# Four orders of a two-block transformer kernel rearranged: bias and mask on VectorE, banks freed and claimed at other places, the last feed-forward group by blocks, a norm moved into a loop

### Which function is being tuned?

```python
# layer 0, eight heads: top_k = 64 keys of each query, by an index score
bias = rel_bias[t5_bucket(sel - t[None, :, None])]
logits = q_b . k_sel * att_scale + bias
logits = where(valid, logits, -inf)
p = softmax(logits)                        ; y_a = p . v_sel
# the gated MLP beside it
y_b = gelu(u) * (w_s * mask . rms_norm(gelu(vg)) + b_s)
# feed-forward of layers 0 and 1
y = conv_b + conv_w[2] * h[t] + conv_w[1] * h[t-1] + conv_w[0] * h[t-2]    # h = x @ w_up
a, b = split(y)                            ; out = (silu(a) * b) @ w_down
# feed-forward of layers 2 and 3
out = (silu(gu[..., :2816]) * gu[..., 2816:]) @ w_down
# memory of layers 2 and 3
mkv = rms_norm_2(mem, norm_mem[i]) @ w_mem_kv[i]
# Forgetting attention
s = q . k * scale + F[t] - F[s]            # F = cumsum(log_sigmoid(f_logit + b))
```

### Which lines change?

- Eight-head attention: the table of one-hot rows is reversed, so that the bias comes out turned; VectorE adds bias (read with a negative stride) and mask for each pair of heads ahead of time (`placed`), and adds the sum to the logits out of PSUM; TensorE's matmuls for bias and mask, ScalarE's `bias_high` and VectorE's `bias_low` go. The exponential reads SBUF.
- Gated MLP: the two banks of the gate are emptied by the four additions; the four products follow later.
- Last feed-forward group: the second half of `up` goes to two banks, its gate is made block by block, and the final `down` begins with block 0 for both tiles of the first 512 columns. The conversion of one more weight unit is placed behind it.
- `take_rows` reads the bank before the weight conversion; the out projection claims its banks one by one.
- Memory norm: its high and low parts are made inside the feed-forward loop, two tiles a pass.
- Forgetting attention: the exponential and logarithm of the forget gate come behind the first pair's exponentials, the scan one step later.

```diff
-                for e in range(2):
-                    for part in (bias_high, bias_low):
-                        pe.matmul(o[e][:, c], anti_r[:, :], part[:, 2 * p + e, T - n:T], start=False, stop=False)
-            for e in range(2):
-                pe.matmul(o[e][:, 0:3 * P], ident_b[:, :], picked_b[:, :], start=False,
-                          stop=True).then_inc(bank_full[LOGIT_BANK[p % 2] + e], 1)
...
+        def placed(p):
+
+            dst = place_bias[p % 2]
+            for t in range(TT):
+                n = T if t else P
+                c = slice(P, 3 * P) if t else slice(0, P)
+                turned = bias[:, 2 * p:2 * p + 2, 0:n]
+                turned = bass.AP(turned.tensor, turned.offset + n - 1, [turned.ap[0], turned.ap[1], [-1, n]])
+                last = dve.tensor_tensor(dst[:, :, c], turned, unpicked[:, c].unsqueeze(1).broadcast_to([P, 2, n]), ALU.add)
+            last.then_inc(biased, 1)
...
-                dve.wait_ge(bias_split, 1)
-                dve.tensor_tensor(bias_low[:, :, :], bias[:, :, :], bias_high[:, :, :].bitcast(F), ALU.subtract).then_inc(bias_split, 1)
+                placed(0)
+                placed(1)
...
+                    dve.wait_ge(biased, p + 1)
                     for e in range(2):
-                        o, _ = full(("logits", 0, p, e))
+                        o, empty = full(("logits", 0, p, e))
+                        dve.tensor_tensor(ab_p[2 * (p % 2) + e][:, :], o[:, 0:3 * P], place_bias[p % 2][:, e, :],
+                                          ALU.add).then_inc(empty, 1)
...
-                        last = dve.tensor_tensor(y, o[:, q * T:(q + 1) * T].rearrange("p (n i) -> p n i", n=2), b, ALU.add)
-                        link(last)
-                        dve.tensor_tensor(y, y, ab_u[:, k, :].rearrange("p (n i) -> p n i", n=2), ALU.mult).then_inc(gm_full, 1)
-                    dve.wait_ge(gm_full, 2 * m + 2)
-                    dve.nop().then_inc(empty, 1)
+                        last = dve.tensor_tensor(ws[:, 2 * k:2 * k + 2, :], o[:, q * T:(q + 1) * T].rearrange("p (n i) -> p n i", n=2),
+                                                 b, ALU.add)
+                    last.then_inc(empty, 1)
...
         def take_rows(u, name, dst, n=256, func=ACT.Copy):
 
-            high(u + RING)
             o, empty = full(name)
             for t in range(TT):
                 last = act.activation(dst[:, t, :], o[:, t * n:(t + 1) * n], func, scale=rstd[:, t:t + 1])
             last.then_inc(empty, 1)
+            high(u + RING)
...
             def part(f, t, h, half=None, end=None):
+                if m == 0 and f == 0:
+                    accs.append(fill((("out", l), t, h), banks[2 * t + h])[1])
...
-        def finish(name, banks, part, after, turn_bank):
+        def finish(name, banks, part, after, turn_bank, second=None):
+            if second is not None:
+                for t in range(TT):
+                    part(0, t, 0)
+                second()
...
+                if final:
+                    pe.wait_ge(end_gate, l + 1)
+                else:
+                    gated()
...
+            def last_group(l, g, n):
+                low(base + 3 * g + 2)
+                scaled_up(0)
+                if l < 2:
+                    dve.wait_ge(conv_ready, 2 * n - 1 - l)
+                    taps(g, 0, up_a, conv_a, range(2)).then_inc(tap_ready, 1)
+                for j in range(2):
+                    if j == 0 and l < 2 or j == 1 and l >= 2:
+                        scaled_up(1)
+                    if l < 2:
+                        dve.wait_ge(end_conv, 2 * l + j + 1)
+                        link(taps(g, 1, up_b, conv_b2, (j,)))
+                    if j == 0:
+                        dve.wait_ge(silu_ready, n)
+                    b = conv_b2 if l < 2 else up_b
+                    link(dve.tensor_tensor(gated[:, j, :], silu_a[:, j, :], b[:, j, :], ALU.mult))
+                    link(dve.tensor_copy(g_high[g % 2][:, j, :], gated[:, j, :]))
+                    dve.tensor_tensor(g_low[g % 2][:, j, :], gated[:, j, :], g_high[g % 2][:, j, :].bitcast(F),
+                                      ALU.subtract).then_inc(gate_ready if j else end_gate, 1)
...
             with dve.Fori(0, PAIRS) as i:
                 group(2, i)
                 group(3, i)
+                if l in MEMORY_NORM:
+                    memory_low(MEMORY_NORM[l], MEM2 + KT * (l - 1), i)
...
-                if s == 0 and l == 2:
-                    act.wait_ge(f_parts, 1)
-                    link(act.activation(f_exp, f_abs, ACT.Exp))
-                    act.activation(f_ln, f_exp, ACT.Ln, bias=1.0).then_inc(f_expd, 1)
                 for j, (kind, p) in enumerate(PAIRS_OF_HEADS):
...
+                if s == 0 and l == 2:
+                    act.wait_ge(f_parts, 1)
+                    link(act.activation(f_exp, f_abs, ACT.Exp))
+                    act.activation(f_ln, f_exp, ACT.Ln, bias=1.0).then_inc(f_expd, 1)
```

More of the change, by code:

```diff
@@ L39 @@
 _at = 0
-for _name, _width in (("ident", 128), ("anti", 128), ("allowed", 384), ("onehot", REL),
+for _name, _width in (("ident", 128), ("allowed", 384), ("onehot", REL),
                       ("causal", 384), ("alibi", 384), ("rowsel", 14), ("tilestart", 256), ("levels", 7 * 64), ("diagonal", 128)):
@@ L155, in tensor_c @@
         return const[:, CONST[name][0]:CONST[name][1]]
-    ident, anti, alibi, causal, rowsel = (tensor_c(n) for n in ("ident", "anti", "alibi", "causal", "rowsel"))
+    ident, alibi, causal, rowsel = (tensor_c(n) for n in ("ident", "alibi", "causal", "rowsel"))
     psum = [nc.alloc_psum_tensor(f"bank{b}", [P, 512], F) for b in range(8)]
@@ L238, in build @@
     xt_loaded = [sem(f"xt_loaded{n}") for n in range(2)]
[L239 to L240 removed]
+    x_split, ik_loaded, late_loaded, conv_loaded, biased = (
+        sem(n) for n in ("x_split", "ik_loaded", "late_loaded", "conv_loaded", "biased"))
     hgrn_loaded, mem_loaded, fox_loaded, gain_loaded = sem("hgrn_loaded"), sem("mem_loaded"), sem("fox_loaded"), sem("gain_loaded")
@@ L577, in down @@
                 if final:
-                    finish(("down", l), (4, 5, 6, 7), part, after, 0)
+                    finish(("down", l), (4, 5, 6, 7), part, after, 0, gated)
                     f = FILLS[(("down", l), "end") if after == 2 else (("down", l), 1, 1)]
@@ L678, in out_unit @@
             wl = wlow[s][:, :].rearrange("p (f c) -> p f c", f=2)
[L679 to L682, removed]
             if l == 0 and m < 2:
@@ L752, in dsa_logits @@
                     r = slice(e * 64, (e + 1) * 64)
-                    pe.matmul(o[e][:, c], ab_q[r, p, t * P:(t + 1) * P], ab_k[r, p, 0:n], start=t == 0, stop=False)
-                for e in range(2):
-                    for part in (bias_high, bias_low):
-                        pe.matmul(o[e][:, c], anti_r[:, :], part[:, 2 * p + e, T - n:T], start=False, stop=False)
-            for e in range(2):
-                pe.matmul(o[e][:, 0:3 * P], ident_b[:, :], picked_b[:, :], start=False,
-                          stop=True).then_inc(bank_full[LOGIT_BANK[p % 2] + e], 1)
+                    last = pe.matmul(o[e][:, c], ab_q[r, p, t * P:(t + 1) * P], ab_k[r, p, 0:n], start=t == 0, stop=t == 1)
+                    if t:
+                        last.then_inc(bank_full[LOGIT_BANK[p % 2] + e], 1)
         def dsa_turned(p):
@@ L1059, in _ @@
         pool.wait_ge(rel_stored, 16)
-        pool.dma_start(bias[:, :, :], bass.AP(scratch.tensor, 0, [[1, P], [REL, A_HEADS], [1, T]])).then_inc(bias_loaded, 16)
+        pool.dma_start(bias[:, :, :], bass.AP(scratch.tensor, 1, [[1, P], [REL, A_HEADS], [1, T]])).then_inc(bias_loaded, 16)
         pool.wait_ge(x_done, 1)
@@ L1183, in group @@
                     for part, src, dst in ((0, up_a, conv_a), (1, up_b, conv_b2)):
+                        if part and g == GROUPS - 1:
+                            continue
                         if part:
-                            act.wait_ge(up_ready, 2 * n if i is None else i * 4 + 2 * n)
+                            act.wait_ge(up_ready, 2 * n - l if i is None else i * 4 + (2 * n - l))
                         for j in range(2):
@@ L1192, in group @@
                         last.then_inc(conv_ready, 1)
-                    act.wait_ge(tap_ready, 2 * n - 1 if i is None else i * 4 + (2 * n - 1))
+                    act.wait_ge(tap_ready, 2 * n - 1 - l if i is None else i * 4 + (2 * n - 1 - l))
                     act.activation(silu_a[:, :, :], conv_a[:, :, :], ACT.Silu).then_inc(silu_ready, 1)
+                    if g == GROUPS - 1:
+                        for j in range(2):
+                            c = FT + 2 * g + j
+                            act.wait_ge(end_up, 2 * l + j + 1)
+                            last = act.activation(conv_b2[:, j, :], up_b[:, j, :], ACT.Identity,
+                                                  bias=conv[:, l, 3, c:c + 1], scale=conv[:, l, 2, c:c + 1])
```

(102 more changed lines are left out.)

66 lines of the change are left out of this document (30 added, 36 removed).

### Where does the old version spend its time?

How to read it: one execution, slowest core, us unless ns; L and a number is a source line. 1 busy time by engine, 2 the same in 40 slices (tenths; PEclk the granted TensorE clock), 3 DMA queues, 4 the chain that set the end, 5 groups by cost and what they waited for, 6 DMA issues and landing times.

```text
span 1309.4 us, 21438 instructions
## 1 busy us (share of the span) xinstructions
PE 1279.9 (98%) x8154; PEld 1134.8 (87%) x8154; DVE 985.7 (75%) x1441; ACT 742.9 (57%) x1089; POOL 17.8 (1%) x34
## 2 busy tenths in 40 slices
PE   8999999999999999999999999999999999999998
PEld 7898888888899988788889787888889997888886
DVE  5785698888778777998887766866666665766665
ACT  5464565555778556755556555644446555644443
POOL 2000000000000001000000000000000000000000
PEclk9999999999999999999999999999999999999999
DMA  9553365555444347465546343655554544555551
GB/s 319 192 161 130 131 213 198 187 188 184 147 136 129 101 156 244 161 208 190 188 153 193 110 149 97 209 187 187 189 192 156 165 138 148 181 189 187 187 187 55
DMA packets 168919, 223.27 MB, mean 171 GB/s; under 512 B 5240, under 2 KB 150784, under 8 KB 168720
## 3 DMA queue, kind: packets, MB, share of 16 engines
q1 hardware_dynamic: 166480, 216.11, 50.2%
q0 software_dynamic: 1936, 5.54, 1.3%
q10 hardware_dynamic: 432, 0.64, 0.1%
HBM read 221.21 MB, written 1.06 MB: 170 GB/s over the span
## 4 chain that ended last, share of the span: by engine, by line
PE 86%; DVE 7%; ACT 4%; DMA 2%; issue 1%; DVEq 0%; ACTq 0%
PE bank L544 21%; PE bank L388 15%; PE bank L389 15%; PE bank L390 15%; PE bank L547 11%; DVE wlow L1552 2%; PE bank L872 2%; ACT whigh L1105 2%; PE bank L631 1%; PE bank L667 1%; PE bank L653 1%; DMA raw<-in_ffn_w_down 1%; PE bank L465 1%; ACT xs L1128 1%; DMA raw<-in_w_in_fox 0%
## 5 line engine op out<-in xcount | busy, mean ns | idle before, releaser
L1552 DVE TENSOR_TENSOR wlow<-raw,whigh 128x2048 fp32r<-128x2048 f32 (+1 forms) x203 | 462.3, 2280 | 145.0 <-ACT whigh L1105 144.5
L1105 ACT ACTIVATE whigh<-raw 128x2048 fp32r<-128x2048 f32 x202 | 385.7, 1912 | 262.9 <-PE bank L390 166.9
L544 PE MATMUL bank<-xn,whigh 128*128 128x512 f32 x1312 | 328.0, 392 | 1.8 <-DVE up_a L1669 1.8
L544 PEld LDWEIGHTS bank<-xn,whigh 128*128 128x128 f32 x1312 | 238.1, 189 | 46.3 <-DVE wlow L1552 2.2
L547 PEld LDWEIGHTS bank<-xn,wlow 128*128 128x128 f32 x1312 | 179.0, 190 | 12.8
L547 PE MATMUL bank<-xn,wlow 128*128 128x256 f32 x1312 | 182.9, 282 | 0.0
L388 PE MATMUL bank<-xn,whigh 128*128 128x256 f32 (+1 forms) x560 | 161.7, 289 | 0.3 <-ACT spread L1135 0.3
L389 PE MATMUL bank<-xn,whigh 128*128 128x256 f32 (+1 forms) x560 | 158.3, 283 | 0.0
L390 PE MATMUL bank<-xn,wlow 128*128 128x256 f32 (+1 forms) x560 | 158.2, 283 | 0.0
L388 PE MATMUL bank<-whigh,g_high 128*128 128x512 f32 x354 | 138.6, 391 | 4.5 <-DVE g_low L1705 3.7
L389 PE MATMUL bank<-wlow,g_high 128*128 128x512 f32 x354 | 137.8, 389 | 0.0
(11 more groups left out here) (291 smaller groups left out, 1761.5 us busy)
## 6 DMA issues: line engine op xcount, KB each, us to landing
raw<-in_ffn_w_up SPq DMA_DIRECT2D x44, 1024.0 KB, 5.1
raw<-in_w_gate_up SPq DMA_DIRECT2D x44, 1024.0 KB, 5.1
raw<-in_ffn_w_down SPq DMA_DIRECT2D x22, 1024.0 KB, 4.9
raw<-in_w_down SPq DMA_DIRECT2D x22, 1024.0 KB, 4.9
raw<-in_c_w_in SPq DMA_DIRECT2D x16, 1024.0 KB, 5.5
raw<-in_ab_w_in SPq DMA_DIRECT2D x14, 1024.0 KB, 7.1
raw<-in_w_in_fox SPq DMA_DIRECT2D x10, 1024.0 KB, 5.4
raw<-in_w_in_moba SPq DMA_DIRECT2D x10, 1024.0 KB, 5.1
```

The costliest lines, as they stand in the source:

```text
L544: pe.matmul(o[:, :].rearrange("p (h t) -> p h t", h=2), wh[:, k, j * P:(j + 1) * P], xn[:, :, k, :], start=k == 0, stop=False)
L1105: act.activation(whigh[s][:, 0:w], raw[s][:, 0:w], ACT.Copy).then_inc(w_high, 1)
L1552: dve.tensor_tensor(wlow[s][:, 0:w], raw[s][:, 0:w], whigh[s][:, 0:w].bitcast(F), ALU.subtract).then_inc(w_low, 1)
```

### How long did it take before?

| | |
|---|---|
| time, median of 3 | 1314.66 us (1313.66 to 1314.68) |
| the profiled execution: time, span | 1311.25 us, 1309.4 us |
| TensorE busy | 1279.9 us (98%) |
| VectorE busy | 985.7 us (75%) |
| ScalarE busy | 742.9 us (57%) |
| share of TensorE in the chain that ended last | 86% |
| shares of VectorE, ScalarE, DMA in that chain | 7%, 4%, 2% |
| granted TensorE clock, mean | 0.997 of full |
| two VectorE additions of 128x384 out of PSUM in the Forgetting attention (from 784.20 us) | 1.02 us |

### Did it help?

Run time went down by 1.7%.

| | before | after |
|---|---|---|
| time, median | 1314.16 us (1310.85 to 1314.68, 4 runs) | 1290.37 us (1290.15 to 1292.04, 4 runs) |
| ratio | | 0.9827, 95% interval 0.9813 to 0.9841 |
| profiled execution: time, span | 1311.25, 1309.4 us | 1290.27, 1288.5 us |
| TensorE busy | 1279.9 us | 1272.3 us |
| TensorE idle (span less busy) | 29.5 us | 16.2 us |

The time fell by 1.73%, 23.8 us between the medians. The range forecast ended at 1295 us, 4.6 us above the result. The two traces differ by 20.9 us; the other 2.9 us are the distance of before's profiled execution from before's median (after's stands 0.1 us from its own).

What follows compares the result with a forecast made beforehand. TensorE, busy 1279.9 of 1309.4 us, was taken to bound the kernel. Matmuls removed 6.4 plus waits shortened 10.5 less 2 for new waits gave 14.9 us, from 1314.66 to about 1300 us, between 1295 and 1307.

Steps and rivals of the forecast that it cites:

- The clock stays full, so TensorE's work and its few waits are the time: Whole kernel: TensorE busy 1279.9 of 1309.4 us at full clock, so its work plus few waits is the time.
- The matmuls for bias and mask: Eight-head attention: eight bias and two mask matmuls per pair go, 1.6 us each, 6.4 us for four pairs.
- Two us allowed for new waits from VectorE's additions: Eight-head stage: logits reach the exponential about 1 us later per pair, weight conversions queue behind; 2 us of new TensorE waits.
- The waits: TensorE's waits that the new orders should shorten, in five places: together about 10.5 us back.
- Out projections: Two "issue" waits, 4.1 us, for a bank emptied after a weight conversion; values first, late claims: about 3.5 back.
- First memory pair: Forgetting attention: wait for the probabilities, 2.9 us, held by the forget-gate exponentials; about 2 back.
- Gate bank: Gate bank wait, 1.7 us; bank now freed after the additions alone, about 1 back.
- Memory norm: Feed-forward that also carries the memory norm: `up_a` wait, 1.8 us; norm spread through the loop, about 1 back.
- Last group by blocks: Final feed-forward gate: 3.7 us in three waits; half the down matmuls can start on block 0, about 3 back.
- VectorE setting the pace of the eight-head stage: Rival: VectorE limits the eight-head stage, TensorE stops about 3 us per pair, 1318 us; slower by over 0.2%: 0.04.

### Why was the prediction wrong?

The change made the kernel 1.73% faster, 1290.37 us where 1300 was forecast within 1295 to 1307. The direction was right; the size was not. What made the kernel faster: 6.4 us of matmuls less on TensorE, about 12.5 us of its waits gone, and about 5 us that TensorE's clock had cost by falling to half speed in places (1.3 us traced in one stage, 0.9 in the start, 2.9 by the clocks of other executions). The forecast had the first, 10.5 of the second with 2 us set against it, and none of the third, which is the largest part of the miss.

**"The clock stays full, so TensorE's work and its few waits are the time": this step failed.** It read the clock off the page, 0.997 in the mean; but 0.003 of 1309.4 us is itself about 4 us. Cut finely, before's trace shows 0.50 for about 3 us behind the 2.87 us wait for the first memory pair's probabilities, and 1.3 us more busy time for the same work in that stage. And that execution was one of the shorter ones. Of 28 others of the same kernel, four had a mean clock of 0.998 and took 1309.9 to 1310.4 us, and nineteen had 0.992 to 0.994 and took 1314.2 to 1315.9. Four lay between with 0.996 and 0.997, 1311.2 to 1313.6 us; only one fell out of this order, with a clock read as 0.944 at 1314.2 us. In the traces of three kernels that keep before's long waits (the matmuls for bias and mask left out, the last group by blocks, the memory norm in the loop) the clock fell behind three of these waits, and the Forgetting stage, unaltered in them, took 117.5 to 118.9 us where before's trace had 115.4. A stage with one fall had 1.3 to 1.9 us more busy time than without, one with two or a longer one 3.1 to 4.2 us.

What tells the clock from the waits: with the kernel's orders all kept and four waits merely filled with matmuls that nobody reads, the kernel took 1309.75 us against 1314.63 (ratio 0.9970, 0.9959 to 0.9981), with mean clocks of 0.996 to 0.999. The full change took away the long waits and with them the clock loss: the eight-head, Forgetting and MoBA stages all show 1.00 granted, the mean clock was 0.998 to 0.999, and its runs took 1290.2 to 1292.0 us. The prediction priced this at nothing. It is worth 1.3 us of the 20.9 between the traces in the Forgetting stage. That the 2.9 us by which before's median stood above its profiled execution are the clock's too is read from the 28 other executions and their clocks; the slower ones were not traced.

**The matmuls for bias and mask: right, 6.4 us.** Busy time of the stage fell by 6.44 us. With the matmuls left out and nothing in their place the kernel took 1308.65 us, but the stage gave 4.8 us only: a wait at the out projection grew from 0.47 to 2.24 us. With the banks claimed singly and the rows taken first, it was gone. The stage then took 129.3 us, 7.2 less than before. So this term needed another part of the change to arrive whole, and the prediction did not see the link.

**Two us allowed for new waits from VectorE's additions: none came.** The additions took 8.5 us, where some 8 were estimated, and no wait of TensorE grew with them. With bias and mask dropped altogether, with ScalarE's rows ahead of the weight conversion and the banks claimed singly, the eight-head stage took 129.3 us; the full change, additions included, took 128.2 with 1.2 us less wait for its gate bank.

**The waits: 10.5 us forecast, about 12.5 returned, at other places than said.**
- Out projections: 3.5 of 4.1 forecast, all 4.1 returned.
- First memory pair: 2 of 2.9 forecast, all 2.87 returned. With this order alone changed the wait was still 0.67 us and the kernel took 1308.75 us.
- Gate bank: 1 forecast, 1.2 returned. The 0.47 us wait at the out projection for the layer's last values went as well; it had no term.
- Memory norm: 1 forecast, for `up_a`. Between the traces it returned 2.95 us: 1.8 for `up_a`, 0.13 of a `wlow` wait, and 1.02 for the first group's `g_low`. The last is not shown to be the change's: in five other kernels that leave the norm where it was, that wait was absent four times and 0.5 us once, and the stage took 201.4 to 202.9 us against 203.3 in before's trace and 200.4 in after's. So the norm's share lies between about 1 and 2.95 us. With the norm in the loop alone the stage took 200.0 us, and the kernel 1309.12 us against 1314.63.
- Last group by blocks: 3 of 3.7 us forecast. One of the three waits put down to it, 1.02 us, stood in a first group. Of the two others the full change returned 0.9 us: in feed-forward 0 1.35 us became 0.39, in feed-forward 1 1.35 became 1.39 in three pieces. Alone the part made no measurable difference, 1312.33 us, ratio 0.9992 (0.9979 to 1.0004). This term was wrong by a factor of three: where the gate came sooner, TensorE stood instead ahead of the transposes behind it (0.39 and 0.41 us) and, in feed-forward 1, twice 0.49 us for the two halves of the gate.

**The sum between the traces:** 6.4 matmuls, 12.5 waits, 1.3 clock and 0.9 at the start, which the change does not touch and which differed by the clock too (0.93 before, 1.00 after), make 21.1 against 20.9 measured. The start's share is by the two levels seen in eight traces, 22.8 us with a lowered clock and 21.8 to 21.9 without. Add 2.9 for the median and it is the 23.8 us between the medians. Against that the forecast's 14.9 lacks the 2 us that it allowed for nothing, about 2 of waits, and about 5 of clock (1.3 + 0.9 + 2.9).

**What stays open:** the gains of the parts measured one at a time add to more than the whole (5.5 + 14.7 + 5.9 + 1.1 = 27.2 us by their ratios, against 22.7), and the memory norm alone gave 5.9 us where its stage shows 3.3. Since a clock loss escaped at one wait can be drawn at another, or not, such parts need not add; but which executions lost what was not traced.

VectorE setting the pace of the eight-head stage, which the prediction named as the strongest way to a slower kernel, did not occur: after's trace has 35.5 us of TensorE work in the 36 us from 97 to 133.

### What carries over to other kernels?

Where TensorE is busy 98% of the time, look at the granted clock in stretches of 2 us behind each of its longest waits, and compare the mean clock of several executions: here a wait of 2 us cost up to 1.9 us more behind it. Price an order by the second releaser of a wait as well as by the first, and place each wait in its stage by its time before crediting a line's total to a change. Compare a stage over several traces before crediting its change to an edit: one that nobody touched differed here by 1.9 us. Work taken off TensorE came back whole only when the banks that it needed next were also free sooner.

### What did the runs show of the hardware?

The clock fell to 0.50 behind waits of 1.75 to 3.2 us, and not every time. In the traces of before and of five kernels made from it: behind the wait of 2.3 to 3.2 us for the probabilities five times in five; behind the first out projection's, 2.03 to 2.06 us, four in five; behind the last one's, 2.08 to 2.24 us, two in five; behind the gate bank's, 1.71 to 1.75 us, once in six. Behind the wait for `up_a`, 1.77 to 1.82 us, it did not fall in any of five, nor behind 0.67 us for the probabilities, nor behind the one wait of 2.24 us at the first layer's out projection (bias and mask matmuls left out): the length of a wait alone does not decide it. In the start it fell behind the two longest waits for the weights' low part, 2.6 and 2.9 us, and behind none of the six of 1.4 to 2.4 us, after's among them. The first counts leave out the kernel whose waits were filled, where it never fell in these stages. A stage with one fall had 1.3 to 1.9 us more busy time, a stage with two or a longer one 3.1 to 4.2. The page "TensorE: Matmul & The Clock Gate" of the Trainium skill, Part 1, says that the number of slow matmuls at a kernel's start varies from run to run with the same program; here something alike was seen in mid-kernel: the unaltered Forgetting stage had one fall in before's trace and two or a longer one in three others, and took 115.4 to 118.9 us.
